# Eight projection rows of two retention heads move from side pieces of linear attention into seven-product row pairs

### Which function is being tuned?

```python
p = rmsnorm(x) @ w_in                      # all projections at once
g_q, g_k, g_v, g_r, g_lr, r_q, r_k, r_v, r_g, a_gla, a_ret = split(p)
log_a = log_sigmoid(g_lr @ w_gla_decay + b) / 16
o_gla = gla_mixer(g_q, g_k, g_v, log_a)    # 4 heads, chunks of 64, state carried from chunk to chunk
o_ret = retention_mixer(rope(r_q), rope(r_k), r_v)   # 4 heads
m = sigmoid(a_gla) * (norm(o_gla) * silu(g_r)) @ w_gla_out + sigmoid(a_ret) * (norm(o_ret) * silu(r_g)) @ w_ret_out
x = x + rmsnorm(m @ w_mix_out)             # then a gated feed-forward block with a convolution
```

### What does the change do?

The number of retention heads whose queries and keys are computed early goes from two to four: eight more rows, so 24 row pairs, and 16 side rows in place of 24. Retention keeps its 28 side pieces; linear attention keeps 36 in place of 68: six in the first tile, four in each of the other seven, two behind the last. GpSimd splits one slab in a tile in place of two. In tiles 1 to 7 the decay product of the next head is issued ahead of the first half of a head's scores, where it stood behind it. As the number of row products is now a multiple of eight, the value blocks behind them take other PSUM and weight slots; waits around the small decay-rank product are set anew for that.

```diff
 ROW_AG = ROW_RET + 4 * HEADS
 ROW_AR = ROW_AG + KT
 
-EARLY_HEADS = 2
+EARLY_HEADS = 4
 A_ROWS = ROW_RET + 4 * EARLY_HEADS
 SIDE_SLABS = N_ROWS - A_ROWS
 SIDE_STEPS = 28
+FIRST_SLOTS = (0, 1, 2, 4, 6, 7)
+TILE_SLOTS = (1, 3, 5, 7)
+LAST_SLOTS = (1, 2)
+PART_HEADS = (0, 3)
 MIXED_STEP = 30
 SIDE_SLOTS = 3
 
...
 NL = len(LEVELS)
 E_BLOCKS = NL + 2
 E_HALVES = 2 * E_BLOCKS
+
+
+def side_slots(t):
+
+    return FIRST_SLOTS if t == 0 else LAST_SLOTS if t == NT else TILE_SLOTS
+
+
+def side_first(t):
+
+    return len(FIRST_SLOTS) + (t - 1) * len(TILE_SLOTS) if t else 0
+
+
+GLA_PIECES = side_first(NT) + len(LAST_SLOTS)
+GLA_QUADS = GLA_PIECES // 2
+assert GLA_PIECES + SIDE_STEPS == 4 * SIDE_SLABS and GLA_PIECES % 4 == 0
+assert NT * len(PART_HEADS) == 2 * (GLA_PIECES // 4 - 1)
+
+
+def side_done(t, lo, hi):
+
+    at = [(side_first(t) + i, slot) for i, slot in enumerate(side_slots(t))]
+    return [i // 2 for i, slot in at if i % 2 and lo <= slot <= hi]
+
+
+def slab_loads(t, lo, hi):
+
+    parts = [(len(PART_HEADS) * t + i, h) for i, h in enumerate(PART_HEADS)]
+    return [p // 2 for p, h in parts if p % 2 and lo <= h <= hi]
 
 
 def interval_table():
...
             block_values_pe(pe)
 
             small_product(pe)
-            for q in range(2):
-                block_evicted(pe, N_BLOCK_PRODS - 4 + q)
+            for n in range(N_BLOCK_PRODS - 3, N_BLOCK_PRODS):
+                block_evicted(pe, n)
             values(EARLY_GROUPS, 0)
             pe.wait_ge(sem["z_copied"], NT)
             values(EARLY_GROUPS, 1)
...
                 values(EARLY_GROUPS + 1, a)
 
         def lr_bank(hf):
-            return psum[:, 4 + hf, :]
+            return psum[:, 2 * value_slot(N_BLOCK_PRODS - 4) + hf, :]
+
+        def block_in_slot(q):
+            return N_BLOCK_PRODS - 4 + (q - value_slot(N_BLOCK_PRODS - 4)) % 4
 
         def z_bank(t):
             return psum[:, 4 + t % 4, :]
...
 
             j = SL_LR % RING
             pe.wait_ge(sem["slab_ready"], SL_LR + 1)
-            for q in range(2, 4):
-                block_evicted(pe, N_BLOCK_PRODS - 4 + q)
+            block_evicted(pe, N_BLOCK_PRODS - 4)
             for hf in range(2):
                 for k in range(KT):
                     cols, sl = slice(k * P, (k + 1) * P), slice(k * SEQ + hf * HALF, k * SEQ + hf * HALF + HALF)
...
 
                 j = n % RING
                 pool.wait_ge(raw_in[j], 16 * (n // RING + 1 + BLOCK_LOADS))
-                pool.wait_ge(sem["u_prod"], N_BLOCK_PRODS - 3 + j)
+                pool.wait_ge(sem["u_prod"], block_in_slot(j) + 1)
                 if n == SL_LR:
                     pack_small(pool, n, j)
                     continue
...
         def gla_sp(sp):
             for t in range(NT):
                 if t:
-                    side_store(sp, 4 * t - 1)
+                    for q in side_done(t - 1, 7, 7):
+                        side_store(sp, q)
                 if t + 1 < NT:
                     gla_log_a_load(sp, 2 * t + 2)
-                side_store(sp, 4 * t)
+                for q in side_done(t, 0, 1):
+                    side_store(sp, q)
                 if t + 1 < NT:
                     gla_log_a_load(sp, 2 * t + 3)
                 if t and t + 1 < NT:
                     sp.wait_ge(sem["g_o"], 2 * t)
                     gla_tile_loads(sp, t + 1)
-                side_store(sp, 4 * t + 1)
-                stream_load(sp, SL_SIDE + 2 * t + 7)
-                side_store(sp, 4 * t + 2)
+                for q in side_done(t, 2, 4 if t else 3):
+                    side_store(sp, q)
+                for n in slab_loads(t, 0, 1):
+                    stream_load(sp, SL_SIDE + 7 + n)
+                for q in side_done(t, 5 if t else 4, 6):
+                    side_store(sp, q)
                 if t:
                     gla_out_store(sp, t - 1)
                     gla_gates(sp, t)
                 if t == NT - 1:
                     ret_early_loads(sp)
-                stream_load(sp, SL_SIDE + 2 * t + 8)
-            side_store(sp, 4 * NT - 1)
+                for n in slab_loads(t, 2, 3):
+                    stream_load(sp, SL_SIDE + 7 + n)
+            for q in side_done(NT - 1, 7, 7):
+                side_store(sp, q)
             ret_first_loads(sp)
-            side_store(sp, 4 * NT)
+            for q in side_done(NT, 0, 1):
+                side_store(sp, q)
             gla_out_store(sp, NT - 1)
-            side_store(sp, 4 * NT + 1)
+            for q in side_done(NT, 2, 3):
+                side_store(sp, q)
 
         def load_exp_ln(act):
 
...
                                                 ALU.mult)
                         nc.gpsimd.tensor_tensor(k_end[:, h, CHUNK:], decay_half(b, E_BLOCKS - 1), key[:, CHUNK:],
                                                 ALU.mult).then_inc(sem["g_kend"], 1)
-                    n = SL_SIDE + 2 * t + 3 + h // 2
-                    (slab_part_lo if h % 2 else slab_part_hi)(pool, n)
+                    last = (sem["g_kend"], min(e + 1, HEADS * (NT - 1)))
+                    if h in PART_HEADS:
+                        part = len(PART_HEADS) * t + PART_HEADS.index(h)
+                        n = SL_SIDE + 3 + part // 2
+                        (slab_part_lo if part % 2 else slab_part_hi)(pool, n)
+                        last = (sem["slab_ready"] if part % 2 else sem["hi_split"], n + 1)
                     if h < 2 and t + 1 < NT:
-                        if h:
-                            pool.wait_ge(sem["slab_ready"], n + 1)
-                        else:
-                            pool.wait_ge(sem["hi_split"], n + 1)
+                        pool.wait_ge(*last)
                         log_a_lo(2 * t + 2 + h)
                         pool.wait_ge(sem["g_la_lo"], 2 * t + 3 + h)
 
...
                     done = nc.tensor.matmul(o, key, query, start=True, stop=True)
                 done.then_inc(sem["g_S"], 1)
 
+            def side(t, slot):
+
+                if slot in side_slots(t):
+                    side_piece(pe, side_first(t) + side_slots(t).index(slot))
+
+            def decay_and_scores(t, h):
+
+                if h + 1 < HEADS:
+                    decay(t, h + 1)
+                elif t + 1 < NT:
+                    decay(t + 1, 0)
+                scores(t, h, 0)
+
             def first_tile():
 
                 decay(0, 0)
                 pe.wait_ge(sem["val_evac"], 4 * N_PLAIN)
-                side_piece(pe, 0)
-                side_piece(pe, 1)
+                side(0, 0)
+                side(0, 1)
                 for h in range(HEADS):
                     scores(0, h, 0)
                     if h + 1 < HEADS:
                         decay(0, h + 1)
-                        side_piece(pe, 2 * h + 2)
                     else:
                         decay(1, 0)
-                        side_piece(pe, 7)
+                    side(0, (2, 4, 6, 7)[h])
                     scores(0, h, 1)
                     if h < 2:
-                        side_piece(pe, 2 * h + 3)
+                        side(0, 2 * h + 3)
 
             first_tile()
             for t in range(1, NT):
-                side = 8 * t
                 key_transposes(t - 1)
-                side_piece(pe, side)
+                side(t, 0)
                 outputs(t - 1, 0)
                 state_inputs(t - 1, 0)
-                scores(t, 0, 0)
-                decay(t, 1)
-                side_piece(pe, side + 1)
+                decay_and_scores(t, 0)
+                side(t, 1)
                 scores(t, 0, 1)
                 state_inputs(t - 1, 1)
                 outputs(t - 1, 1)
-                side_piece(pe, side + 2)
-                scores(t, 1, 0)
-                decay(t, 2)
-                side_piece(pe, side + 3)
+                side(t, 2)
+                decay_and_scores(t, 1)
+                side(t, 3)
                 scores(t, 1, 1)
                 out_transposes(t - 1, 0)
-                side_piece(pe, side + 4)
-                scores(t, 2, 0)
-                decay(t, 3)
-                side_piece(pe, side + 5)
+                side(t, 4)
+                decay_and_scores(t, 2)
+                side(t, 5)
                 scores(t, 2, 1)
                 out_transposes(t - 1, 1)
-                side_piece(pe, side + 6)
-                scores(t, 3, 0)
-                if t + 1 < NT:
-                    decay(t + 1, 0)
-                side_piece(pe, side + 7)
+                side(t, 6)
+                decay_and_scores(t, 3)
+                side(t, 7)
                 scores(t, 3, 1)
-            side = 8 * NT
-            side_piece(pe, side)
+            side(NT, 0)
             outputs(NT - 1, 0)
-            side_piece(pe, side + 1)
+            side(NT, 1)
             outputs(NT - 1, 1)
             out_transposes(NT - 1, 0)
-            side_piece(pe, side + 2)
+            side(NT, 2)
             out_transposes(NT - 1, 1)
-            side_piece(pe, side + 3)
+            side(NT, 3)
 
 
 
...
```

(34 more changed lines are left out.)

### What does the profiler show before the change?

The page is one execution under the profiler, slowest core; times in us unless marked ns, Lnnn a source line. Parts: engine busy times, 40 slices in busy tenths (PEclk is TensorE's granted clock), DMA queues, the critical chain, the costliest instruction groups (busy, mean ns, idle before and its releaser), DMA issues. The chain is left out here.

```text
span 2233.9 us, 27950 instructions
## 1 busy us (share of the span) xinstructions
PE 2190.7 (98%) x10354; PEld 1813.5 (81%) x10354; DVE 1292.8 (58%) x1582; ACT 711.6 (32%) x1151; POOL 1431.4 (64%) x944
## 2 busy tenths in 40 slices
PE   8999999999999999999998999999999999999998
PEld 7888888889878888886776888878777888887887
DVE  6422222222536666668888443235768777779988
ACT  4323333321222222212222211105534444434445
POOL 5787777766456555579774358890589999982000
PEclk9999999999999999999999999999999999999999
DMA  4233333332373334265655656644222223247563
GB/s 181 91 122 102 106 111 111 107 111 95 125 246 99 128 114 134 93 193 170 185 169 188 202 203 223 234 135 167 76 67 85 85 85 85 85 144 259 168 221 137
DMA packets 183093, 315.19 MB, mean 141 GB/s; under 512 B 13040, under 2 KB 93168, under 8 KB 182960
## 3 DMA queue, kind: packets, MB, share of 16 engines
q1 hardware_dynamic: 182816, 313.35, 43.0%
q10 hardware_dynamic: 144, 0.07, 0.0%
HBM read 223.19 MB, written 90.18 MB: 140 GB/s over the span
## 5 line engine op out<-in xcount | busy, mean ns | idle before, releaser
L434 PE MATMUL psum<-act_hi,w_hi 128*128 128x512 f32 x1272 | 506.1, 398 | 2.4 <-POOL w_lo L3442 1.2
L436 PE MATMUL psum<-act_hi,w_lo 128*128 128x512 f32 x1272 | 497.5, 391 | 0.0
L435 PE MATMUL psum<-act_lo,w_hi 128*128 128x512 f32 x1272 | 496.7, 390 | 0.0
L434 PEld LDWEIGHTS psum<-act_hi,w_hi 128*128 128x128 f32 x1272 | 240.0, 189 | 52.0 <-POOL w_lo L3442 2.5
L436 PEld LDWEIGHTS psum<-act_hi,w_lo 128*128 128x128 f32 x1272 | 239.6, 188 | 51.2
L435 PEld LDWEIGHTS psum<-act_lo,w_hi 128*128 128x128 f32 x1272 | 240.0, 189 | 47.0
L468 POOL TENSOR_TENSOR w_hi<-w_raw,zero_col 128x1024 fp32r<-128x1024 f32 x53 | 109.1, 2059 | 169.1 <-PE psum L436 150.8
L1075 POOL TENSOR_TENSOR w_lo<-w_raw,w_hi 128x512 fp32r<-128x512 f32 x80 | 105.4, 1317 | 64.8 <-ACT w_hi L1033 64.8
L471 POOL TENSOR_TENSOR w_lo<-w_raw,w_hi 128x1024 fp32r<-128x1024 f32 x53 | 143.6, 2710 | 4.1
L434 PE MATMUL psum<-w_hi,act_hi 128*128 128x512 f32 (+1 forms) x384 | 139.7, 364 | 1.8 <-DVE act_lo L509 1.6
L436 PE MATMUL psum<-w_hi,act_lo 128*128 128x512 f32 (+1 forms) x384 | 139.3, 363 | 0.0
(11 more groups left out here) (364 smaller groups left out, 5031.0 us busy)
## 6 DMA issues: line engine op xcount, KB each, us to landing
w_raw<-in_w_stream SPq DMA_DIRECT2D x181, 512.0 KB, 4.4
proj_scratch<-stage SPq DMA_DIRECT2D x40, 512.0 KB, 5.1
r_x<-proj_scratch SPq DMA_DIRECT2D x64, 256.0 KB, 3.7
w_raw<-ffn_scratch SPq DMA_DIRECT2D x55, 256.0 KB, 2.9
value_scratch<-stage SPq DMA_DIRECT2D x24, 512.0 KB, 3.6
proj_scratch<-side_out SPq DMA_DIRECT2D x48, 256.0 KB, 2.4
ffn_scratch<-u_lin_v SPq DMA_DIRECT2D x22, 512.0 KB, 6.2
w_raw<-ffn_scratch SPq DMA_DIRECT2D x22, 512.0 KB, 4.4
```

Of the source, the lines that this page charges most:

```text
L434: nc.tensor.matmul(o, s_hi, m_hi, start=start, stop=False)
L435: nc.tensor.matmul(o, s_hi, m_lo, start=False, stop=False)
L436: return nc.tensor.matmul(o, s_lo, m_hi, start=False, stop=stop)
```

### What were the times without the change?

| what | value |
|---|---|
| time, median of 3 runs | 2236.4 us (2234.52 to 2236.74) |
| the profiled execution: time, span | 2235.74 us, 2233.9 us |
| TensorE busy | 2190.7 us (98%) |
| VectorE, ScalarE, GpSimd busy | 1292.8, 711.6, 1431.4 us |
| granted TensorE clock, whole span | 0.996 |

### What happened to the run time?

New time over old: 1.0083, so slower.

The changed kernel takes 2254.5 us (median of 4 runs, 2252.25 to 2256.95) against 2236.0 us for the kernel before (median of 4 runs): it is slower, with a ratio of 1.0083 (95% interval 1.0071 to 1.0095). The profiled execution took 2256.95 us, its span is 2255.1 us, 21.2 us above the span of before. TensorE is busy 2188.2 us, hardly less than the 2190.7 us of before, and idle 23.7 us more.

A forecast was written before the change was run, and what follows sets the result against it. TensorE was taken to set the pace, with a loop through VectorE and GpSimd leaving it partly idle in linear attention. Gains of 66.5, twice 3 and 1 us, 73.5 in all, stood against 75.6 us: 2238 us, between 2227 and 2249.

The forecast's parts named there:

- the prediction's sum: Whole kernel: 73.5 us gained in linear attention and at the decay-rank product, against 75.6 us paid for four row pairs.
- The price of the row pairs: Row pairs, TensorE never idle: four more pairs of 84 products at 0.225 us cost 75.6 us, all on the path.
- The saving at the decay-rank product: Small decay-rank product: 1 us gained where it no longer waits for the last value block.
- The gain in the first tile: First tile of linear attention: 3 us gained, as the loop fills part of what the removed pieces leave.
- The size of a middle tile: Linear attention: 29 us a tile against 38.5 us before; TensorE needs 27.7 us of it; seven tiles gain 66.5 us.
- the idle 1.5 us of the second head: Each linear-attention tile: the second head's loop outlasts TensorE's some 5.6 us of work, leaving TensorE about 1.5 us idle.
- the loop of mask, states, normalisation, queries, keys and scores: Linear attention, one head's scores to the next: about 7.2 us in the first two heads, with small query product and gaps.
- The order of decay products: Linear attention: decay products ahead of the scores hide the loop wholly only in the opposing case; forecast tiles take 29 us.
- The strongest case for the other side: Linear attention: decay products ahead of scores hide the loop wholly, tiles 27.7 us, kernel 2225 us; chance of faster 0.33.

### Why was the prediction wrong?

The forecast was 2238 us (2227 to 2249), nearly no change; measured were 2254.5 us, 18.5 us slower. The main cause: eight rows cost 76.9 us more ahead of linear attention, and linear attention gave back only 62 us (332 to 270 us), since TensorE, once full there, now waits for GpSimd's keys (22.1 us, before 1.6 us); then retention starts late, because the lead that GpSimd had on it fell from 8.7 to 4.8 us. Laid beside the prediction's sum, the two profiled executions show where the time went (us, positive is longer; the spans differ by 21.2 us):

| stretch | forecast | measured |
|---|---|---|
| row pairs and first tile of linear attention, up to its first key scaling | 75.6 - 1 - 3 = 71.6 | 76.2 |
| the next six tiles | 6 x -9.5 = -57.0 | -50.3 |
| last tile and tail of linear attention, first twelve steps of retention | -9.5 - 3 = -12.5 | -10.7 + 5.6 = -5.1 |
| sum | 2.1 | 20.8 |

- **The step that failed: the sum ended at the last tile.** It counted what linear attention gives up and gives back, and put retention's change at nothing without a reason. But the side pieces behind the last scores were also the time in which retention's tables, queries and keys were loaded and rotated. With fewer of them GpSimd came late: TensorE stood for 5.6 us and then ran at a mean clock of 0.60 for 6 us. With retention's first loads issued ahead of a store and a gate load, the changed kernel took 2244.4 us, 9 to 10 us less; the same edit in the kernel before was worth some 2 us. So some 7 to 8 us of the loss are this one omission (10.1 - 1.7 by the medians, 8.7 - 2.0 by the ratios), and the table's last stretch, 7.4 us short, agrees.
- **The price of the row pairs held.** Four pairs of 84 products of 0.225 us were to cost 75.6 us: ScalarE's copy of the interval table, the mark in front of linear attention, moved from 650.22 to 727.07 us, 76.85 us. In profiles of five variants with the same front it lay between 725.0 and 729.8 us, so 1 us more or less can't be read from it.
- **The saving at the decay-rank product did not come.** The forecast gave 1 us for a product that no longer waits for the last value block. That wait of 1.5 us is gone, but in its place TensorE waits 1.7 us, before 0.3 us, for VectorE to hand over that product's parts.
- **The gain in the first tile was sized too high.** Forecast were 3 us, measured 0.7 us (52.6 to 52.0 us from the table copy to the first key scaling). Profiles of variants that are the same up to there show 52.6 and 55.1 us before, 50.4 to 52.0 us after, so the table's sum up to the first key scaling is firmer. The loop filled what the two pieces (5.4 us) left: TensorE waits 4.6 us for keys in this tile, where the decay product stayed behind the scores, and a step of it takes 6.6 us.
- **The size of a middle tile held, its gain in part.** Forecast were 29 us, measured 29.5 us, and the idle 1.5 us of the second head was there (1.43 us in its scores, waiting for the keys). The mechanism was right: the loop of mask, states, normalisation, queries, keys and scores takes 7.3 us beside 5.9 us of TensorE's work. That it is this loop, and not VectorE's amount of work, was borne out in part: with VectorE's sum over levels cut from 1.99 to 0.43 us the kernel gained only 4 to 6 us and a tile was still 28.9 us or more; with GpSimd's keys cut from 2.1 to 1.0 us it gained 8 to 10 us and a tile took 28.5 us. TensorE's wait for keys still stood at 14.0 us then, so the keys are not the whole of it. VectorE's work, put at 26.7 us a tile from a stretch of one and a half tiles, is 25.3 us over six.
- **Five tiles gave 43.9 us, not 47.5 us, and the sixth only 6.3 us.** In the sixth ScalarE waited 3.6 us for a log-decay load, TensorE stood still for about 2.0 us, and its clock was at the lower level in the next few us (0.76 in the mean of 936 to 942 us). With retention's first loads ahead, an edit that acts only behind this tile, TensorE stood there for 1.4 us, the clock stayed at 1.00 and the tile took 30.7 us in place of 32.1. What earlier log-decay loads would be worth, here and in the other tiles, was not tried and stays open.
- **The order of decay products was judged fairly.** The forecast gave them part of the loop, not the whole. With the scores put ahead of the decay products again the kernel took 2258.5 us, 4 to 6 us more.
- **The strongest case for the other side did not come.** It was that the new order hides the loop wholly, with tiles of 27.7 us. Starting keys beside the queries of the same head, so that GpSimd and VectorE overlap, is no way to get there: the kernel took 2282.5 us then, about 30 us more.

### What carries over to other kernels?

Filler work on the fullest engine is also a cover for the chains of the others: before taking it away, lay out the loop that it hides, head by head, and forecast the stage by the longer of the two, not by the busy time of the fullest engine. Then follow the change past the end of the stage: what did the next stage load and prepare under the same cover, and does that preparation still fit? Here a reorder of a few loads took some 10 us off the changed kernel, about as much as the loss that remained.

### What did the hardware show that was not expected?

VectorE and GpSimd lose time when operations with two inputs in SBUF run at once on both. With keys and queries laid over each other the query product of 128 elements took 1.33 us in the mean, 0.28 us alone; in this stretch of that run it took 2.17 us, and the keys 2.81 us:

```profile
853.24 1.31 DVE L1706 TENSOR_TENSOR q_lev<-e_t,g_x 128x896 f32<-128x896 f32 x1 [0.88 <-ACT e_t L1553]
853.67 2.81 POOL L1630 TENSOR_TENSOR k_lev<-e_t,g_x 128x896 f32<-128x896 f32 x1
854.47 2.17 DVE L1710 TENSOR_TENSOR q_g<-e_t,g_x 128x128 f32<-128x128 f32 x1
```

The small product ends when the keys do. The Trainium skill, page "SBUF — State Buffer", section "SBUF: two separate sides", says that of a VectorE instruction with two SBUF inputs and a GpSimd instruction that reads SBUF, whichever starts first holds the ports that they share for its whole length and the other is blocked. The trace agrees: the small product, 0.28 us alone, ended at 856.64 us, just behind the keys at 856.48 us.

TensorE's clock fell after short idleness in the changed kernel's trace: after 1.73 us without work at 656 us, ahead of which TensorE had been busy without a break since 630 us, the granted clock was 0.50 (1.2 GHz) from 660 to 662 us, and after 1.96 us at 936 us it was 0.50 from 940 to 942 us (mean clock 0.77 and 0.76 over 6 us). It is not so each time: with retention's first loads ahead, TensorE stood for 1.75 and 1.44 us at the same two places, and the clock stayed at 1.00.
